# Up and pooled-gate projections by seven block products in a decoder layer

### What is the reference?

```python
z, xbc, dt, q, k, v, ig, fg, og, up, gl = jnp.split(u @ lw['w_in'], _IN_OFFSETS, axis=-1)
xbc, conv_new = causal_conv(xbc, conv_s, lw['conv_w'], lw['conv_b'])
...
y, ssd_new = ssd_scan(x5, dtp, A, bm..., cm..., ssd_s...)
...
y_pool, pool_new = pool_mix(up, pool_s, pool_valid, lw['pool_w'], lw['pool_scale'])
g = jax.nn.sigmoid(gl + lw['gate_b']).reshape(b, t, N_BRANCH, D_MODEL)
merged = (g[:, :, 0] * (y_ssd @ lw['w_br_ssd'])
          + g[:, :, 1] * (y_m @ lw['w_br_mlstm'])
          + g[:, :, 2] * (y_pool @ lw['w_br_pool']))
```

### What does the change do?

The four `up` and four `gate2` blocks become fast blocks. Their weight sums are made by GpSimd, and for `up` 2, `up` 3 and `gate2` 0 by VectorE inside scan steps 1 to 3. The input's forms are kept from the input blocks and copied by ScalarE to a second place before the scan, so VectorE no longer makes them anew. VectorE's sums of the results stand inside the scan steps; a fast block has 14 units (a unit is half a product), and the fills of a step are 8, 4 and 2 units. The order of products outside the input and q/k/v blocks has p5 ahead of p7, and with it the places of the result sums move in the later fast blocks. ScalarE's copy for the first conv block stands ahead of the row exponentials.

```diff
+MID_BLOCKS = [("up", i) for i in range(4)] + [("gate2", i) for i in range(4)]
+FAST_BLOCKS = IN_BLOCKS + MID_BLOCKS + QKV_BLOCKS + SCAN_BLOCKS + BR1_BLOCKS
...
-SERIES = ("P1", "p6", "P2", "p7", "p5", "Q4", "p3")
+SERIES = ("P1", "p6", "P2", "p5", "p7", "Q4", "p3")
...
+            sum_weights("up", 0)
...
+            sum_weights("up", 1)
...
-                pool.wait_ge(up_copied, 2 * g + 2)
+                pool.wait_ge(c11_out, FAST["up", g] + 1)
+                pool.wait_ge(sums_out, SUMS * (FAST["up", g] + 1))
...
             for g in range(4):
                 pooled(g)
+            sum_weights("gate2", 1)
...
-                if part == 0:
+                if name != "br2":
+                    fast_part(name, i, rhs, *((0, 8), (8, 12), (12, FAST_UNITS))[part])
+                elif part == 0:
                     dense_half(name, i, rhs, 0)
...
-            dense_half("gate2", 2, uT, 0)
+            fast_part("gate2", 2, uT, 0, 8)
...
             fast_keep("xbc", 0)
+            fast_c11("xbc", 0)
             row_exponentials()
             z_rest(1)
-            fast_c11("xbc", 0)
...
+            for k in (0, 1, 3):
+                nc.scalar.copy(scan_forms[k], in_forms[k]).then_inc(forms_ready, 1)
...
+            def weights_summed(name, i):
+
+                b, n = AT[name, i], FAST[name, i]
+                XT1, XT2, XT4 = sums_of(name, i)
+                dve.wait_ge(w_loaded[b % RING], 16 * (b // RING))
+                dve.wait_ge(group_done, after(*FAST_BLOCKS[n - 2], "Q4"))
+                v.tensor_tensor(XT1, quarter(b, 0, 0), quarter(b, 0, 1), ALU.add).then_inc(weight_sums, 1)
+                dve.wait_ge(weight_sums, WSUMS * n + 1)
+                v.tensor_tensor(XT2, XT1, quarter(b, 1, 1), ALU.add).then_inc(weight_sums, 1)
+                v.tensor_tensor(quarter(b, 0, 1), quarter(b, 0, 1), quarter(b, 1, 1), ALU.add).then_inc(weight_sums, 1)
+                dve.wait_ge(weight_sums, WSUMS * n + 2)
+                v.tensor_tensor(XT4, XT2, quarter(b, 1, 0), ALU.add).then_inc(weight_sums, 1)
+                dve.wait_ge(weight_sums, WSUMS * n + 4)
+
             dve.wait_ge(z_silu, 8)
             for s in range(NS):
+                x = MID_BLOCKS[s] if s < 5 else MID_BLOCKS[5] if s == 7 else None
                 ssd_inputs(s)
+                if 1 <= s <= 5:
+                    fast_c12(*MID_BLOCKS[s - 1])
                 ssd_exponents(s)
                 if s == 7:
                     merge_half(2, 1)
+                if x:
+                    fast_second(*x)
+                if 1 <= s < 4:
+                    weights_summed(*MID_BLOCKS[s + 1])
                 ssd_weights(s)
                 ssd_results(s)
+                if x:
+                    fast_third(*x)
                 ssd_finish(s)
+                if x:
+                    fast_c21(*x)
...
-            F5, F6, F7, F3 = qkv_forms
-            do(v.tensor_tensor(F5, corner(uT, 0, 1), corner(uT, 1, 1), ALU.subtract), forms_ready)
-            do(v.tensor_tensor(F6, corner(uT, 0, 0), F5, ALU.subtract), forms_ready)
-            do(v.tensor_tensor(F3, corner(uT, 1, 0), F6, ALU.subtract), forms_ready)
```

More of the change, by code:

```diff
@@ L86 @@
 SCAN_BLOCKS = [("gate0", i) for i in range(4)] + HEAD_BLOCKS
-FAST_BLOCKS = IN_BLOCKS + QKV_BLOCKS + SCAN_BLOCKS + BR1_BLOCKS
+MID_BLOCKS = [("up", i) for i in range(4)] + [("gate2", i) for i in range(4)]
+FAST_BLOCKS = IN_BLOCKS + MID_BLOCKS + QKV_BLOCKS + SCAN_BLOCKS + BR1_BLOCKS
 FAST = {x: n for n, x in enumerate(FAST_BLOCKS)}
@@ L226, in program @@
         no_rows = proj[:, 28:30, :].rearrange("p a t -> p (a t)")[:, 0:D]
-        SQ = [G[:, i, :] for i in (0, 1, 4, 6)]
+        SQ = [work[:, a:a + NT] for a in (0, 2048, 7168, 7712)]
+        inv_sd = work[:, 1028:1028 + NT]
         cpad = merged[:].rearrange("p a t -> p (a t)")
@@ L249, in program @@
         NCB = len(CB)
-        in_forms = [proj[:, t:t + 2, :].rearrange("p a t -> p (a t)").rearrange("p (q t) -> p q t", q=4) for t in (20, 22, 24, 26)]
         four_tiles = lambda t: t.rearrange("p (q t) -> p q t", q=4)
         f7 = uT[:, 0:4, HALF:NT]
-        qkv_forms = [four_tiles(work[:, 0:1088]), four_tiles(work[:, 2564:3652]), f7, four_tiles(work[:, 6656:7744])]
+        in_forms = [four_tiles(proj[:, t:t + 2, :].rearrange("p a t -> p (a t)")) for t in (20, 22, 24)]
+        in_forms = [in_forms[0], in_forms[1], f7, in_forms[2]]
         scan_forms = [four_tiles(G[:, a:a + 2, :].rearrange("p a t -> p (a t)")) for a in (3, 5)]
@@ L258, in program @@
         late_sums = [shared[:, a:a + 512].rearrange("p (q n) -> p q n", q=4) for a in (0, 512, 1024)]
+        odd_sums = [t.rearrange("p (q n) -> p q n", q=4) for t in (work[:, 7168:7680], work[:, 7680:8192], G[:, 2, 0:512])]
         br1_out = work[:, 0:2 * NT].rearrange("p (m t) -> p m t", m=2)
@@ L323, in forms_of @@
         def forms_of(name, i):
-            if (name, i) in SCAN_BLOCKS:
-                return scan_forms
-            return {"qkvo": qkv_forms, "br1": br1_forms}.get(name, in_forms)
+            return {"z": in_forms, "xbc": in_forms, "br1": br1_forms}.get(name, scan_forms)
         def sums_of(name, i):
-            return late_sums if (name, i) in SCAN_BLOCKS + BR1_BLOCKS else in_sums
+            if (name, i) in IN_BLOCKS:
+                return in_sums
+            return odd_sums if name == "up" and i % 2 else late_sums
         def out_tile(name, i, m):
@@ L338, in out_tile @@
                 return br1_out[:, m, :]
-            if name == "gate0":
+            if name in ("gate0", "gate2"):
                 return gs[:, m, :]
             return proj[:, qkv_tile(2 * i) + m if name == "qkvo" and i < 12 else 2 * i - 12 + m if name == "qkvo"
-                        else 20 + 2 * i + m if name == "gate1" else 12 + 2 * i + m, :]
+                        else 20 + 2 * i + m if name in ("gate1", "up") else 12 + 2 * i + m, :]
         def parts_of(name, i):
@@ L556, in sum_weights @@
                 XT1, XT2, XT4 = sums_of(name, i)
+                before_ = IN_BLOCKS[-1] if name == "up" else FAST_BLOCKS[n - 1]
                 pool.wait_ge(w_loaded[b % RING], 16 * (b // RING))
-                if n:
-                    pool.wait_ge(group_done, after(*FAST_BLOCKS[n - 1], "p5"))
+                if name == "up" and i:
+                    pool.wait_ge(group_done, after(*before_, "Q4"))
+                elif n and name != "up":
+                    pool.wait_ge(group_done, after(*before_, "p5"))
                 add(XT1, quarter(b, 0, 0), quarter(b, 0, 1))
@@ L564, in sum_weights @@
                 pool.wait_ge(weight_sums, WSUMS * n + 2)
-                if n:
-                    pool.wait_ge(group_done, after(*FAST_BLOCKS[n - 1], "Q4"))
+                if n and name != "up":
+                    pool.wait_ge(group_done, after(*before_, "Q4"))
                 add(XT4, XT2, quarter(b, 1, 0))
@@ L578, in _ @@
                     pool.dma_start(rowcopy[20:24, :], G[64:68, 5, :]).then_inc(rows_copied, 16)
+            pool.wait_ge(stored, n_stored[0])
             pool.wait_ge(conv_tail, 12)
@@ L582, in _ @@
             store(conv_s, tail[:, :, 3:35])
+            sum_weights("up", 0)
             pool.wait_ge(stored, n_stored[0])
+            pool.wait_ge(rows_copied, 48)
+            pool.wait_ge(tok_ready, 4)
+            sum_weights("up", 1)
             pool.wait_ge(conv_pre, 13)
@@ L639, in _ @@
             store(ssd_p, sT)
+            sum_weights("gate2", 2)
             for n in range(4):
+                if n == 2:
+                    sum_weights("gate2", 3)
                 pool.wait_ge(ssd_updone, n + 1)
@@ L778, in fast_part @@
                 wide = order is SERIES_WIDE
-                formed = {"z": 0, "xbc": 0, "br1": 11}.get(name, 8 if (name, i) in SCAN_BLOCKS else 4)
+                formed = {"z": 0, "xbc": 0, "br1": 7}.get(name, 4)
                 for u in range(first, last_):
@@ L797, in fast_part @@
                             pe.wait_ge(weight_sums, WSUMS * n + 3)
-                            pe.wait_ge(forms_ready, 8 if formed == 4 else formed + 3)
+                            pe.wait_ge(forms_ready, formed + 3)
                             if not wide:
@@ L810, in fast_part @@
                         else:
-                            pe.wait_ge(forms_ready, 11 if formed == 8 else formed + 4)
+                            pe.wait_ge(forms_ready, 7 if formed == 4 else formed + 4)
                             pe.wait_ge(sums_out, SUMS * n + 3)
@@ L945, in pool_linear @@
                 b0, a0 = AT["poolw", 0], ACCS["poolw", 0]
+                e = FAST["gate2", 0]
                 if n0 == 0:
                     wait_block(b0)
+                    pe.wait_ge(c11_out, e + 1)
+                    pe.wait_ge(sums_out, SUMS * e + 2)
                 for n in range(n0, n1):
@@ L951, in pool_linear @@
                     pe.wait_ge(acc_free[n % 2], (a0 + n) // 2 + 1)
+                    if n == 1:
```

(85 more changed lines are left out.)

### Where does the old version spend its time?

How to read it: one execution, slowest core, us unless ns; L and a number is a source line. 1 busy time by engine, 2 the same in 40 slices (tenths; PEclk the granted TensorE clock), 3 DMA queues, 4 the chain that set the end, 5 groups by cost and what they waited for, 6 DMA issues and landing times.

```text
span 1345.7 us, 15197 instructions
## 1 busy us (share of the span) xinstructions
PE 1256.1 (93%) x5860; PEld 911.0 (68%) x5860; DVE 637.3 (47%) x1158; ACT 247.4 (18%) x399; POOL 347.1 (26%) x350
## 2 busy tenths in 40 slices
PE   5989999999999999999999999998999989999954
PEld 2667888877877888888887777766668644444421
DVE  0768565555447132236566566563464581111117
ACT  1221221121111010012222222320100111111114
POOL 0434325980002243431111044441200010000020
PEclk9989999999999999999999999999999999999987
DMA  9711332122524212223122355548660546999933
GB/s 389 281 69 65 102 93 86 59 96 66 190 91 157 94 63 94 92 107 85 45 87 50 136 172 188 189 150 319 249 255 33 207 172 222 342 340 356 326 127 124
DMA packets 46615, 214.26 MB, mean 159 GB/s; under 512 B 5457, under 2 KB 19121, under 8 KB 32329
## 3 DMA queue, kind: packets, MB, share of 16 engines
q1 hardware_dynamic: 32720, 158.18, 32.8%
q0 software_dynamic: 13824, 55.13, 11.6%
HBM read 181.60 MB, written 32.05 MB: 159 GB/s over the span
## 4 chain that ended last, share of the span: by engine, by line
PE 76%; DVE 11%; DMA 9%; ACT 2%; issue 1%; POOL 0%; SPq 0%; DVEq 0%; ACTq 0%; POOLq 0%
PE PS L819 30%; PE PS L759 17%; PE PS L1339 5%; PE PS L1240 4%; DMA proj<-in_wexp 3%; PE PS L1357 3%; DMA ring<-in_wstream 2%; DMA ring<-in_wexp 2%; DMA G<-in_rowv 1%; PE PS L1184 1%; PE PS L923 1%; PE PS L954 1%; PE PS L837 1%; DVE proj L1907 1%; PE PS L1114 1%
## 5 line engine op out<-in xcount | busy, mean ns | idle before, releaser
L819 PE MATMUL PS<-uT,ring 128*128 128x272 f32 x736 | 185.7, 397 | 2.9 <-ACT merged L1426 2.9
L819 PEld LDWEIGHTS PS<-uT,ring 128*128 128x128 f32 x736 | 139.4, 191 | 34.2 <-issue 6.2
L759 PE MATMUL PS<-proj,ring 128*128 128x272 f32 x512 | 121.5, 393 | 1.6 <-ACT proj L1529 1.6
L759 PE MATMUL PS<-uT,ring 128*128 128x272 f32 x512 | 120.7, 393 | 0.0
L759 PEld LDWEIGHTS PS<-uT,ring 128*128 128x128 f32 x512 | 96.4, 190 | 23.9 <-issue 5.2
L759 PEld LDWEIGHTS PS<-proj,ring 128*128 128x128 f32 x512 | 96.3, 190 | 22.9 <-ACT proj L1529 2.1
L551 POOL TENSOR_TENSOR shared<-ring 128x512 f32<-128x512 f32 x16 | 20.4, 1275 | 225.2 <-PE PS L819 175.8
L819 PE MATMUL PS<-proj,ring 128*128 128x272 f32 x288 | 73.6, 401 | 3.2 <-DVE proj L1798 1.6
L1339 PE MATMUL PS<-proj,work 128*128 128x512 f32 x160 | 71.9, 603 | 4.2 <-DMA proj<-in_wexp 4.2
L551 POOL TENSOR_TENSOR work<-ring 128x512 f32<-128x512 f32 x22 | 29.5, 1341 | 168.5 <-PE PS L819 168.4
L819 PEld LDWEIGHTS PS<-proj,ring 128*128 128x128 f32 x288 | 55.1, 193 | 17.3 <-issue 6.0
(11 more groups left out here) (512 smaller groups left out, 2037.3 us busy)
## 6 DMA issues: line engine op xcount, KB each, us to landing
ring<-in_wstream SPq DMA_DIRECT2D x79, 1024.0 KB, 5.0
proj<-in_wexp SPq DMA_DIRECT2D x10, 3072.0 KB, 13.3
ring<-in_wexp SPq DMA_DIRECT2D x6, 3072.0 KB, 12.7
expert_rows<-proj SPq DMA_DIRECT2D x16, 512.0 KB, 13.2
proj<-in_caug POOLq DMA_DIRECT2D x10, 514.0 KB, 6.0
out_cm_s<-proj POOLq DMA_DIRECT2D x10, 514.0 KB, 6.9
proj<-in_wstream SPq DMA_DIRECT2D x4, 1024.0 KB, 9.6
expert_rows<-proj POOLq DMA_DIRECT2D x1, 4096.0 KB, 14.3
```

The costliest lines, as they stand in the source:

```text
L759: last = mm(acc(mi)[:, h, :], wblk(b % RING, kt, mi), rhs[:, kt, h * HALF:(h + 1) * HALF], start=kt == 0, stop=kt == KT - 1)
L819: last = mm(PS[:, bank, 0:HALF], w[:, q, :], t[:, q, :], start=new and q == 0, stop=q == 3, skip_group_check=True)
```

### How fast was the old version?

| what | value |
|---|---|
| median of 3 runs (range) | 1347.09 us (1342.46 to 1350.5) |
| profiled execution: its own time, its span | 1347.89 us, 1345.7 us |
| TensorE matmuls busy | 1256.1 us, 93% |
| VectorE busy | 637.3 us, 47% |
| GpSimd busy | 347.1 us, 26% |
| ScalarE busy | 247.4 us, 18% |
| mean granted TensorE clock | 0.984 |

### Faster or slower?

The edit cost 0.51% of the run time.

The changed kernel takes 1353.2 us (median of 14 runs, 1347.22 to 1357.57) against 1345.28 us for the kernel before (14 runs, 1341.71 to 1350.5). The ratio is 1.0051, with a 95% interval of 1.0039 to 1.0064: 7.9 us slower.

The account below looks back on a forecast made before the run. TensorE was taken to bound the stage. Removed matmuls -14.7 us, earlier copy -2.9 and new waits +10.5 summed to -7 us: 1340 us from 1347, likeliest range 1331 to 1349 us.

Parts of the forecast that it names:

- the removed work: Eight blocks shortened from 64 to 56 matmuls: 64 matmuls at 0.229 us leave TensorE's path, 14.7 us less.
- the new waits by length: Scan steps 1 to 3: decay weights ready at 11 to 12.5 us against 9.2 us of cover, about 8.5 us of wait.
- 2 us were added elsewhere: Remaining scan steps and handoffs: 2 us more of new wait.
- a wait was priced at its length: Scan: new TensorE waits entered the sum as +10.5 us, with no term for a lower clock.
- 2.9 us returned by the earlier copy: First conv block: ScalarE's copy ahead of the row exponentials returns the 2.9 us that TensorE waits there once.
- their mutual stretching as the way to be slower: First five scan steps: GpSimd's pooling and VectorE's sums stretch each other, waits 4 to 5 us each, 1355 us; slower 0.12.

### Why was the forecast wrong?

**The outcome and its cause.** The change was 7.9 us slower (1.0051, 1.0039 to 1.0064), where 7 us faster was forecast. The cause is VectorE's chain in the scan steps. With the result sums and weight sums put into it, and stretched by GpSimd's pooling, it ends after the matmuls that cover it: TensorE's waits for the decay weights rose from 0.8 to 10.3 us, and the half clock behind the waits took 8.5 us more (mean granted clock 0.92 over 212 to 300 us and 0.96 over 300 to 345, both 1.00 before). That the waits would come was forecast, and nearly at their length; what was not forecast is the half clock, and that the gain set for an earlier ScalarE copy would not come. Without the pooling arithmetic and with the weight sums moved behind the decay weights the changed kernel took 1329.1 us, with no more than 1.4 us of that wait and a clock of 1.00.

**What was right: the removed work.** The forecast took 64 matmuls at 0.229 us off TensorE's path, 14.7 us. The count fell from 5860 to 5796, and from the last scan step to the sample's state update, where the waits are those of before, the trace shows 1.83 us less for each of two blocks, each shortened by eight matmuls. With no pooling arithmetic and the weight sums behind the decay weights the kernel gains 17.5 us (interval 7.5 to 22 us).

**What was right: the new waits by length.** Forecast was that the decay weights would be ready 11 to 12.5 us after the fill's start, against 9.2 us of cover; that makes 1.8 to 3.3 us of wait in each of steps 1 to 3 (2 to 3.5 was written), and 2 us were added elsewhere, 10.5 us together. In step 1 they were ready after 11.7 us. Measured in steps 1 to 3: 2.38, 2.38 and 3.00 us, and 1.30 and 1.21 us in steps 0 and 4; less the 0.8 us of before, that is 9.5 us. The wait of 2.33 us for the last result sum ahead of the second pooled product is offset in part by 1.1 us less waiting for ScalarE.

**The step that failed: a wait was priced at its length.** The sum had no term for the clock and gave no reason for that. In the changed kernel's trace the waits of 2.38, 2.38, 3.00 and 2.33 us are each followed by a stretch at 1.2 GHz instead of 2.4 (behind the first three a pair of matmuls takes 2.02 us, not 1.08), the shorter ones of steps 0 and 4 are not. It showed in the trace of before too: its wait of 2.93 us for ScalarE is followed by a mean clock of 0.76 from 96 to 106 us, and eight matmuls there take 3.96 us instead of 2.00:

```profile
94.74 3.96 PE L819 MATMUL PS<-uT,ring 128*128 128x272 f32 x8 [2.93 <-ACT merged L1426]
```

Eight idle additions in VectorE's chain of the kernel before confirmed it with dense blocks: 11.6 us more waits, about 8.5 us of half clock, ratio 1.0171. The Trainium skill, on the page "TensorE: Matmul & The Clock Gate" in the section "HAM oscillation — how this bites in real kernels", describes a kernel whose waits for DMA between bursts of matmuls send the clock back to half each time. Here waits for VectorE did so, at a cost of 8.5 us, but not each of them. With the term the forecast would have been about 1349 us (1340 plus 8.5); the step below makes most of the rest.

**The smaller step that failed: 2.9 us returned by the earlier copy.** Moving ScalarE's copy for the first conv block ahead was to give back a wait of 2.9 us. TensorE no longer waits for ScalarE near 95 us, and runs 5 us ahead at 100 us. But VectorE's next sum that TensorE needs ends only 2 us sooner (120.83 us instead of 122.87): GpSimd's weight sums stretch the convolution ahead of it (three operations took 4.97 us, 2.32 us undisturbed; in the kernel before 4.10). So near 121 us TensorE waits 4.17 us for VectorE instead of 1.19, with half clock behind:

```profile
120.98 3.68 PE L835 MATMUL PS<-proj,ring 128*128 128x272 f32 x8 [4.17 <-DVE merged L1814]
```

With the copy back at its place the first wait returns, the second shrinks to 1.2 us, and the time is 1349.9 us. The gain was not on the path. Just ahead of the scan the changed kernel loses another 1.7 us: GpSimd makes weight sums of `up` 0 there, beside which three VectorE operations on 128x384 take 1.51 us each instead of 0.56, and TensorE waits 1.44 us for a result sum of the last input block. In all, the change reaches the scan 1.25 us late, where 2.9 us early was forecast; with this and the half clock the sum would have been about 1353 us. The start of the scan is uncertain by some microseconds: in two other traces with the input part of the kernel before it is 188.94 and 187.61 us, not 191.47, so the change may lose more there.

**GpSimd and VectorE.** The forecast named their mutual stretching as the way to be slower and priced that way at 1355 us, with a chance of 0.12; the measured time is close to it, but by luck: it came by half clock in place of the waits of 4 to 5 us that were supposed, and the pooled products waited for VectorE, not for GpSimd. Without GpSimd's pooling the waits of 2.38, 2.38 and 3.00 us were 1.55 us each, and the changed kernel took 1336.5 us; the kernel before gained nothing by the same removal (0.9989, 0.9964 to 1.0014). The Trainium skill, on the page "SBUF — State Buffer" in "Who interferes with whom", says that a VectorE instruction with two inputs in SBUF contends with a GpSimd instruction that reads SBUF. The trace agrees: an addition of 128x512 that takes 0.69 us took 1.42 beside a GpSimd copy, and the result sums from PSUM stayed at 0.44 us throughout the scan.

**The order of VectorE's work.** With the same weight sums placed behind the decay weights, in VectorE's idle time before the scan's product, the kernel took 1342.8 us (0.9964, 0.9943 to 0.9984), 10.4 us less.

**What stays open.** Up to the sample's state update (390 us in the kernel before) the terms found are -12.8 us for the 56 matmuls removed by then, +9.5 of waits for the decay weights, +1.2 at the pooled products, +8.5 of half clock and +1.25 ahead of the scan, together +7.7 us; by the starts of the same instructions the loss there is 8.2 us. Over the whole kernel, with all 64 matmuls, the terms make +5.8 us against the measured 7.9, so about 2 us are not assigned. In the later fast blocks, where the places of the result sums moved, the same matmuls take 5.2 us longer from 764 to 905 us (of the kernel before) and 5.0 us less from there to 946, 1.7 us of either by half clock; which part of that belongs to the moved places was not tried.

### What carries over to other kernels?

Where TensorE is the bound, removed matmuls are worth their time only if the chain on the other engine that they covered still ends first; compare that chain's end with the shortened cover step by step, with its operations at the lengths that they have beside GpSimd. Price a TensorE wait of some microseconds at its length plus the half clock that the trace shows behind such waits. Work that must go onto a chained engine goes behind the operation that another engine waits for, into the time in which the engine itself waits.

### What was not expected of the hardware?

The half clock cost nearly as much as the waits (8.5 against 9.5 us), and it does not follow each wait alike: in one execution, that with the copy put back, eight matmuls behind a wait of 2.93 us took their usual 2.07 us, where in the trace of before the same wait was followed by 3.96. Without the pooling arithmetic there were three waits of 1.55 us; the mean clock stayed at 1.00 behind the first (222 to 232 us) and fell behind the other two (0.90 from 232 to 242 us and 0.86 from 252 to 264 us). Stretching by GpSimd that is free in one kernel (0.9989 without it) was worth 16.7 us in its changed form.
